# Other places for three tiles within 128 bytes, in an eight-core transformer trunk

**Profiler page.** How to read it: one execution, slowest core, us unless ns; L and a number is a source line. 1 busy time by engine, 2 the same in 40 slices (tenths; PEclk the granted TensorE clock), 3 DMA queues, 4 the chain that set the end, 5 groups by cost and what they waited for, 6 DMA issues and landing times.

```text
span 951.9 us, 15487 instructions; the slowest of 8 cores (950.9 to 951.9 us)
## 1 busy us (share of the span) xinstructions
PE 939.8 (99%) x6001; PEld 890.7 (94%) x6001; DVE 709.7 (75%) x1229; ACT 505.3 (53%) x919; POOL 16.0 (2%) x33
## 2 busy tenths in 40 slices
PE   9999999999999999999999999999999999999997
PEld 7899999999999999999999999999988899978885
DVE  5875676766789986897769866989843366689896
ACT  5612333344467732683357534765434455589985
POOL 0100000010000000000000000000000010000000
PEclk9999999999999999999999999999999999999999
DMA  8511111143212222222223221222173164299994
GB/s 261 181 67 45 46 66 48 64 132 113 67 47 88 89 89 67 89 90 89 68 67 103 98 84 50 90 89 89 67 235 130 45 187 160 69 319 312 346 321 157
DMA packets 32520, 114.77 MB, mean 121 GB/s; under 512 B 3920, under 2 KB 5072, under 8 KB 32320
## 3 DMA queue, kind: packets, MB, share of 16 engines
q1 hardware_dynamic: 29808, 103.30, 32.8%
q0 software_dynamic: 2496, 10.47, 3.6%
q10 hardware_dynamic: 144, 0.02, 0.0%
HBM read 113.25 MB, written 0.52 MB: 120 GB/s over the span
## 4 chain that ended last, share of the span: by engine, by line
PE 91%; DVE 4%; ACT 2%; issue 1%; DMA 1%; SPq 0%; DVEq 0%; ACTq 0%
PE PS L596 21%; PE PS L758 20%; PE PS L583 19%; PE PS L790 17%; PE PS L939 5%; PE PS L588 2%; DVE X L1980 1%; DVE W_lo L1866 1%; PE PS L1009 1%; PE PS L996 1%; DMA X<-x_in 1%; PE PS L638 1%; PE PS L981 1%; DVE raw L1855 0%; PE PS L665 0%
## 5 line engine op out<-in xcount | busy, mean ns | idle before, releaser
L790 PE MATMUL PS<-A_hi,W_hi 128*128 128x320 f32 x384 | 118.7, 309 | 0.0
L790 PE MATMUL PS<-A_hi,W_lo 128*128 128x320 f32 x384 | 118.7, 309 | 0.0
L790 PE MATMUL PS<-A_lo,W_hi 128*128 128x320 f32 x384 | 118.5, 309 | 0.0
L1866 DVE TENSOR_TENSOR W_lo<-raw,W_hi 128x512 fp32r<-128x512 f32 (+1 forms) x160 | 84.8, 554 | 13.9 <-ACT W_hi L1133 7.3
L1150 ACT CAST W_hi<-raw 128x1024 fp32r<-128x1024 f32 x51 | 53.3, 1047 | 61.0 <-PE PS L583 29.8
L1588 DVE TENSOR_TENSOR W_lo<-raw,W_hi 128x1024 fp32r<-128x1024 f32 x51 | 62.2, 1221 | 27.4 <-ACT W_hi L1150 26.8
L1980 DVE TENSOR_TENSOR X<-X,PS 128x320 f32<-128x320 f32 x128 | 60.4, 484 | 29.2 <-PE PS L790 28.0
L758 PE MATMUL PS<-G_lo,W_hi 128*128 128x320 f32 x256 | 79.0, 309 | 0.0
L758 PE MATMUL PS<-G_hi,W_hi 128*128 128x320 f32 x256 | 79.0, 309 | 0.0
L758 PE MATMUL PS<-G_hi,W_lo 128*128 128x320 f32 x256 | 78.9, 308 | 0.0
L1118 ACT ACTIVATE W_hi<-raw 128x512 fp32r<-128x512 f32 x96 | 60.1, 633 | 27.1 <-PE PS L790 24.8
(11 more groups left out here) (334 smaller groups left out, 2476.6 us busy)
## 6 DMA issues: line engine op xcount, KB each, us to landing
raw<-weights SPq DMA_DIRECT2D x129, 512.0 KB, 3.7
X<-weights SPq DMA_DIRECT2D x24, 512.0 KB, 11.2
in_g<-weights SPq DMA_DIRECT2D x16, 512.0 KB, 10.7
spare<-weights SPq DMA_DIRECT2D x9, 512.0 KB, 11.3
M<-weights SPq DMA_DIRECT2D x9, 512.0 KB, 10.9
M<-bias_in POOLq DMA_DIRECT2D x13, 320.0 KB, 9.2
X<-x_in SPq DMA_DIRECT2D x8, 320.0 KB, 9.4
X<-x_in POOLq DMA_DIRECT2D x8, 320.0 KB, 9.1
```

Source lines behind the costliest of these rows:

```text
L790: last = pe.matmul(down_ps(i, bank), down_w(fb, i, name, w)[:, P * m:P * (m + 1)], b, start=start and m == 0 and p == 0, stop=(m == len(ti ...
L1866: last = dve.tensor_tensor(lo, of(name), hi, ALU.subtract)
```

**Old kernel.**

| | before |
|---|---|
| time, median of 3 | 954.84 us (954.58 to 954.87) |
| profiled execution, its own time | 953.77 us |
| its span, slowest core | 951.9 us (cores 950.9 to 951.9) |
| granted TensorE clock | 0.998 to 1.000 of full speed |
| PE busy | 939.8 us, 99% |
| PEld (weight loads) busy | 890.7 us, 94% |
| DVE busy | 709.7 us, 75% |
| ACT busy | 505.3 us, 53% |
| DMA | 114.77 MB, mean 121 GB/s |

**Task.**

```python
for layer in range(DEPTH):                       # DEPTH = 2
    h = rms_norm(x, mix_norm[layer])
    if layer % 2 == 0:
        x = x + retention_pool_mixer(h, ab_w_in[i], ab_gn_gain[i], ab_w_pool[i], ab_pool_scale[i], ab_w_out[i])
    else:
        x = x + chunk_attention(h, c_w_qkv[i], c_rel_bias[i], c_w_out[i])   # 16 heads, own chunk + 8 before
    x = x + squared_relu_mlp(rms_norm(x, ffn_norm[layer]), w_ffn_in[layer], w_ffn_out[layer])   # 1024 -> 4096 -> 1024
return rms_norm(x, final_norm)
```

**Change tried.** Three pads that nothing reads or writes are put into the core's memory. The tiles stand one behind the other, each at a multiple of 32 bytes.

```diff
         G_hi = sb("G_hi", [P, KT, HALO + WIN], F32R)
+        sb("pad_ahead", [P, 16])
         G_lo = sb("G_lo", [P, KT, HALO + WIN], F32R)
+        sb("pad_behind", [P, 16])
         a_at = place()
...
         fin = sb("fin", [P, 8])
+        sb("pad_m", [P, 24])
         m_at = place()
         M = sb("M", [P, 14080])
```

**Effect.** The kernel needs nearly the same time, 0.29% more.

The change makes the kernel slower: 957.75 us against 954.93 us for the kernel before on the same chips, a ratio of 1.0029 with a 95% interval of 1.0019 to 1.0038. The profiled execution's cores span 954.2 to 954.8 us, against 950.9 to 951.9 us before, at the same granted clock (0.998 to 1.000).

What follows compares the result with a forecast made beforehand. The prediction took TensorE to bound the kernel, busy for 99% of the span. Its sum was 954.8 - 1.0 (N and AT) - 0.2 (G) = 953.6 us, with a range of 952.5 to 955.1 us.

Steps and rivals of the forecast that it cites:

- That TensorE bounds the kernel: Whole kernel: TensorE busy for 99% of the span, 91% of the last-ending chain; only what a matmul costs can change.
- the reading of the stationary tiles: 512-column matmuls: N at 32 has median 395 ns, H at 0 389; moving N and AT to 0 saves 1.0 us.
- The third tile: G, stationary at 64 and 0 by turns: said to lie between N and H, with 396 ns for its lo tile.
- The sum: Whole kernel: 954.8 - 1.0 - 0.2 = 953.6 us, from N and AT moved to 0 and G_lo's shift.
- For the moving operand the trace shows no such cost: 320-column matmuls, most of the span: A at 0 and T at 32 both take 309 ns; nothing expected there.
- The way to the other side: Three-pass chains: G_lo out of step adds 1 ns on some 1,500 matmuls, giving 955.3 us; over 0.2% slower had 0.08.
- a gain of 1.2 us: Stationary operands: 1.0 us counted for N and AT moved to 0, and 0.2 us for G_lo's shift.

**Why the prediction was wrong.**

The main cause of the measured 2.8 us is the two pads of 64 bytes around G_lo. They change where the operands of matmuls stand to each other, TensorE then starts its matmuls further apart, and TensorE has no slack here. With these two pads alone the kernel took 957.55 us against 955.22. The loss has two halves.

First half, 1.2 us: the last MLP's H products lost their step with the weights. The pads around G_lo pushed the weight tiles 128 bytes on, while H stayed. With H and the weights at the same place within 256 bytes a matmul of 512 columns starts every 226.7 ns; with 128 bytes between them every 233.4 ns (mean over the last 155 matmuls, 232.4 on three cores of the changed kernel). A shift by 128 bytes of all tiles behind G_lo, with nothing moved within 128 bytes, made the kernel 1.0012 times as long and H's stretch 45.00 us instead of 43.80; a shift by 256 cost nothing (0.9999); moving every tile by 128, H included, cost nothing (1.0001); and the changed kernel with its weights put back into step had H at 43.83 us and a ratio of 1.0016 instead of 1.0029.

Second half, about 1.5 us: G_lo's own shift by 64 bytes. That is what the kernel with the weights back in step still pays, 955.83 us against 954.45, or 1.7 us when its matmul starts are added up from the 97th on. It is spread over products that read G: in the first MLP 768 matmuls took 1.2 us more than before, the stretch of layer 1's keys and attention 0.3, the heads of layer 0 0.25, layer 1's values and queries 0.2; the products that read T gave 0.2 back. M's new place, which that kernel has too, showed no loss of its own: with M moved alone the ratio was 0.9999 (0.9988 to 1.001), and the 768 matmuls were as before. How the shift makes these matmuls slower stays open.

Point by point:

- That TensorE bounds the kernel, and that only the cost of a matmul can change, was right in the main: the slower stretches of TensorE add up to what the clock shows. About 0.3 us of them lies in the values of layer 0, where the slowest core also waited 0.7 us for VectorE's part of a weight tile.
- The step that failed is the reading of the stationary tiles: that N at 32 within 128 bytes costs 395 ns and H at 0 costs 389, and that N and AT moved to 0 would save 1.0 us. After the change their stretches took 0.03 and 0.04 us less. The difference between N and H was real, and it was a matter of place, but its coordinate was wrong. It is the distance to the moving weights within 256 bytes: H went from 43.80 to 45.00 us when the weights moved. N went from 32 bytes off the weights to 128 off, and stayed at 48.3 us. Put really in step, by 56 floats ahead of M, N's stretch took 47.52 us and the kernel 953.37 against 954.45 us. Two tiles at two places can't show which coordinate counts, and the forecast chose the one in which the pads had been described. The third tile spoke against it already: G_lo, at 64 and 0 by turns, was said to lie between N and H, but its 396 ns lie above both.
- From that came the second miss: the weights were taken as unmoved, because a move by 128 bytes leaves their place within 128 as it was. The sum had no term for H, whose tile stood still, and that term was 1.2 us.
- "For the moving operand the trace shows no such cost" was wrong. It rested on A and T both showing 309 ns. The 768 matmuls of the first MLP that read G took 0.78 us more after the change, 1.0 ns each. A place that costs a nanosecond can hardly be seen in a mean printed in whole nanoseconds, but a thousand such matmuls make 1 us.
- The way to the other side that was named, a G_lo out of step with G_hi that costs 1 ns on each matmul that touches or follows it, was right in kind and in size per matmul in the first MLP. It was priced at 1.5 us, and the kernel with that part and no loss in H was 1.4 us slower than the one before. But the forecast set it against a gain of 1.2 us that didn't come (953.6 and 1.5 make 955.1, not the 955.3 it named), and left it at the edge of its range.
- The range ended at 955.1 us. It allowed for a gain of 2.3 us and for a loss of 0.3, though the trace had shown only that places cost something and not which places are good.

Contention with DMA was a rival for H, because in 25 us of H's stretch (915 to 940 us into the run) the DMA engines' share rose from 0.84 to 0.99 with the change. It is ruled out: with M alone moved the share was 0.99 at 318 GB/s, with the weights back in step 0.96 at 321 GB/s, and both times core 2 did its 112 matmuls as before, not 109. So is a lower clock, which was 1.00 in all these windows, and a rhythm taken over from N: with M alone moved, N stood 128 bytes off the weights, as the change puts it, and H kept its 226.7 to 227.2 ns. On four cores two to four late starts came on top, up to 1.7 us in all; the longest wait among them, 0.9 us, was for VectorE's part of a weight tile, and the pace before them was that of H in step.

The distance within one matmul fits H, and N put in step; it can't explain the rest. Worked out from the sizes, G's rows stand at all four multiples of 64 within 256 bytes, each as often as the others, and a shift of the weights by 128 bytes only exchanges the distances among them. Yet with all tiles behind G_lo moved by 128 bytes, the 768 matmuls took 112.90 us instead of 112.59, and layer 1's values and queries 68.06 instead of 68.24. The products of T, whose distance to the weights stayed, took 84.60 us instead of 84.78. So more counts than a matmul's own pair, such as the place of an operand of the matmul before or behind it; which isn't shown.

The Trainium skill, page "SBUF — State Buffer", section "Operand start alignment", states as a rule of legality that an operand starts at a multiple of its element's size. All layouts here keep that rule; their times differ by up to 0.4% (0.9988 to 1.0029), so a legal place is not yet a free one.

The Trainium skill, page "TensorE: Matmul & The Clock Gate", section "Step-by-step: what each phase is for", says that TensorE reads SBUF through two independent ports, one for the moving operand and one for the weight load. In this case the weight load itself keeps its median of 188 ns for N before and with M moved by either pad, which agrees. But the distance between matmul starts depends on where both operands stand to each other (226.7 or 233.4 ns for H), so in their timing the two reads are not independent here, and the measurement decides. Where on the way they meet isn't shown.

**What to carry to other kernels.**

In a kernel whose time is dense matmuls with a weight load each, unused bytes between tiles are not neutral. Where all tiles of a stretch stand alike, as N's and H's do, count where the stationary and the moving operand stand to each other within 256 bytes, and start with distance 0, which was the best of the three tried for N (0, 32 and 128) and of the two for H (0 and 128). Where rows stand at several places, as G's do, that count doesn't give the time, and a trace has to. A pad ahead of one tile moves all tiles behind it, so compare pairs, not tiles. To read such an effect, lay the starts of twin matmuls of two traces beside each other: where nothing waits, the sums repeat to a few hundredths of a microsecond from core to core, where the clock needs many runs to see 0.1%.

**What the runs showed of the hardware that was not expected.**

- The distance from one matmul's start to the next, at 512 columns with a weight load each, had a steady 226.7 ns or 233.4 ns for H (232.4 on three cores) and 228.4 to 233.5 ns for N on the same instructions: for H by the distance of the operands within 256 bytes, for N 228.4 at distance 0 and 232.2 to 233.5 at 32 and 128. All eight cores gave the same figure for H to 0.1 ns in six of the nine kernels.
- The slow case is a rhythm, not an even slowdown. On core 2 of the changed kernel, H's starts are 229 and 237 or 238 ns apart by turns; on core 7 of the same kernel they run through seven values from 228 to 241 ns with a mean of 232.4. In the fast case of core 2 before the change they are 226 or 227 ns throughout. Two rhythms for one layout mean that the way in counts too; what chooses between them was not tried.
- Moving all tiles together by 128 bytes, or those behind G_lo by 256, reproduces every stretch of the table within 0.03 us. No other period, such as 64 for small distances, was looked for.
- Open: why the distance counts, and whether G_lo's shift costs by its distance to G_hi or to the weights. With G_lo moved, G in the first MLP took 113.37 us where the weights stood 128 bytes on and 113.78 where they stood 256 on, so the place beside the weights has a part in it; more isn't shown.
